# Order of work and of loads changed in a hybrid decoder layer: the first tile by weight rows, squares and additions spread, casts moved

### What is the reference?

```python
mod = c @ w_ada + b_ada;  shift, scale, gate = split(mod, 3)
h = rmsnorm(x, g_pre) * (1 + scale) + shift
p = h @ w_in                       # val | glu | zA | u | v | zB | gA | gB, 1024 columns each
a = p.val * sigmoid(p.glu)
y = causal_depthwise_conv(a, width 31) + conv_b
y = silu(layernorm(y)) * silu(p.zA);          y_a = y @ w_conv_out
s = tril(w_s) @ layernorm(gelu(p.v)) + b_s    # per head, in chunks of 128 positions
y_b = (gelu(p.u) * s * silu(p.zB)) @ w_sgu_out
merged = sigmoid(p.gA) * y_a + sigmoid(p.gB) * y_b
x = x + gate * (merged @ w_o);    out = rmsnorm(x, g_final)
```

### Which lines change?

The program of every engine is written in another order, and some work goes to another engine. Shapes and results are the same.

- **First tile.** Gate and val weights come as sixteen transfers of 128 rows x 1024 columns (512 KB, pieces of 4 KB in memory), each cast by one GpSimd instruction. `first_tile` runs eight jobs side by side in the eight banks, row block by row block, for gate and then for val. ScalarE's and VectorE's casts are gone. All eight sigmoids have their own sg buffer.
- **Loads.** x of tile 1 is loaded between the gate and the val rows, x of tile 2 after the val rows. Taps are loaded in tile 1 and built into Toeplitz blocks in tile 2 (before: tiles 3 and 4). The two vw loads go from tile 0 to tiles 5 and 6. One late cast goes to each of tiles 2 to 7 and of the eight groups (before: two in each of tiles 1 to 4, then one to group 2).
- **Gate bias.** It is loaded into gateb in tile 0, as one row among 127 of zeros, and enters the first accumulation; `gate_rows` becomes a copy.
- **Third stage.** `squares_at` spreads the squares and shortens their waits by one addition; GpSimd takes one `rstd` between additions. In tile 0 all eight u jobs come ahead of the statistics jobs. Piece n takes slot `SLOT[n]`.
- **Tail.** Of the last tile's four row blocks ScalarE and GpSimd finish two, after VectorE's residuals.

```diff
+SLOT = [(0, 2, 3, 1)[n % 4] for n in range(len(STREAM))]
+def squares_at(i, place):
+    if i == 0:
+        return {6: (0, 1), 7: (2,), 8: (3,), 9: (4,), 10: (5,), 11: (6,), 12: (7,)}.get(place, ())
+    return {3: (0, 1, 2, 3, 4), 4: (5,), 5: (6,), 6: (7,)}.get(place, ())
...
+            def first_tile(kind, cast0):
+                jobs = [None] * 8
+                for kc in range(8):
+                    on.wait_ge("pool_cast", cast0 + kc + 1)
+                    on.wait_ge(*h_ready(0, kc))
+                    for j in range(8):
+                        if kc == 0:
+                            jobs[j] = take(kind, 0, j)
+                        w = gluw[(0 if kind == "gate" else 1) + 2 * (j // 4)]
+                        last = pe.matmul(jobs[j][:, :], w[:, kc, (j % 4) * 128:(j % 4) * 128 + 128], h_strip(0, kc),
+                                         start=(kc == 0), stop=(kc == 7))
...
-                for j in range(8):
-                    if j >= 2:
-                        on.wait_ge("pool_s2", 7 * i + j - 1 if j > 2 else 7 * i + 1)
+                for j in squares_at(i, place):
+                    if j > 2:
+                        on.wait_ge("pool_s2", 7 * i + j - 2)
...
-                    if j == 3:
-                        squares(i)
+                    squares(i, j)
...
                     if kc == 0:
-                        dve.tensor_scalar(out=gateb[:, sl], in0=gt_f[0][:, sl], scalar1=col(C_C, 0), scalar2=None,
+                        on.wait_ge("ld_bgate", 16)
+                        dve.scalar_tensor_tensor(out=gateb[:, sl], in0=gt_f[0][:, sl], scalar=col(C_C, 0),
+                                                 in1=gateb[:, sl], op0=ALU.mult,
...
-            out_rows_of(NT - 1)
+            residual(NT - 1, 0)
+            residual(NT - 1, 1)
+            rank2 = residual(NT - 1, 2)
+            rank3 = residual(NT - 1, 3)
+            finish_rows(NT - 1, 2, rank2)
+            finish_rows(NT - 1, 3, rank3)
...
+            def cast_rows(n):
+                kc = n % 8
+                on.wait_ge("ld_gw%d" % n, 16)
+                src = gate_f[kc] if n < 8 else val_f[kc]
+                pool.tensor_copy(out=glu_all[:, n // 8:4:2, kc, :], in_=src[:, :, :]).then_inc(sem["pool_cast"], 1)
...
-                    for u in range(4):
-                        rstd(u, 5)
                 for j in range(1, 8):
+                    if i > 0 and j in (3, 5, 7):
+                        rstd((j - 3) // 2, 5)
...
+            for kc in range(8):
+                sp.dma_start(out=gate_f[kc].ap(), in_=win_rows(kc, "gate")).then_inc(sem["ld_gw%d" % kc], 16)
+            on.wait_ge("pool_cast", 4)
+            for u in range(4):
+                load_x(1, u)
+            for kc in range(8):
+                sp.dma_start(out=val_f[kc].ap(), in_=win_rows(kc, "val")).then_inc(sem["ld_gw%d" % (8 + kc)], 16)
+            on.wait_ge("pool_cast", 8)
+            for u in range(4):
+                load_x(2, u)
```

More of the change, by code:

```diff
@@ L70, in pe_order @@
             o += [("mod", 0, 3), ("mod", 0, 4)]
+        if i == 0:
+            o += [("gate", 0, j) for j in range(8)] + [("val", 0, j) for j in range(8)]
+            o += [("tr", 1, k) for k in range(8)]
+            continue
         o += [("gate", i, j) for j in range(4)] + [("val", i, j) for j in range(4)]
@@ L360, in tensor_program @@
             transposes(0, 7)
-            for i in range(NT):
+            def first_tile(kind, cast0):
[9 more added lines that the diff above has]
+                                         start=(kc == 0), stop=(kc == 7))
+                        if kc == 7:
+                            last.then_inc(sem["pe_" + kind], 1)
+            first_tile("gate", 0)
+            first_tile("val", 8)
+            for kc in range(8):
+                transposes(1, kc)
+            for i in range(1, NT):
                 if i == 2:
@@ L425, in tensor_program @@
                     in_proj("zb", i, j, w)
-                for j in range(7):
+                before = 8 if i == 0 else 7
+                for j in range(before):
                     in_proj("u", i, j, piece(i, "u", j // 4))
@@ L434, in tensor_program @@
                               stop=True).then_inc(sem["pe_stat"], 1)
-                in_proj("u", i, 7, piece(i, "u", 1))
+                for j in range(before, 8):
+                    in_proj("u", i, j, piece(i, "u", 1))
                 for j in range(8):
@@ L486, in scalar_program @@
                                func=AF.Copy).then_inc(sem["act_row"], 1)
-            for q in range(4):
-                cast_quarter(0, q)
             for kc in (0, 2, 4, 6):
@@ L600, in scalar_program @@
                                    func=AF.Sigmoid).then_inc(sem["act_ga"], 1)
+            for u in range(2):
+                on.wait_ge("pool_rstd", 4 * NT + 32 + 4 * (NT - 1) + u + 1)
+                act.activation(out=xf_[u][:, :], in_=xf_[u][:, :], func=AF.Copy,
+                               scale=rstd1[u]).then_inc(sem["act_fin"], 1)
         def vector_program(dve):
```

191 lines of the change are left out of this document (91 added, 100 removed).

### What does the profiler show before the change?

The page is one execution under the profiler, slowest core; times in us unless marked ns, Lnnn a source line. Parts: engine busy times, 40 slices in busy tenths (PEclk is TensorE's granted clock), DMA queues, the critical chain, the costliest instruction groups (busy, mean ns, idle before and its releaser), DMA issues.

```text
span 1554.2 us, 21059 instructions; the slowest of 8 cores (1536.9 to 1554.2 us)
## 1 busy us (share of the span) xinstructions
PE 1384.0 (89%) x6630; PEld 652.4 (42%) x6630; DVE 770.1 (50%) x1300; ACT 574.1 (37%) x900; POOL 340.8 (22%) x307
## 2 busy tenths in 40 slices
PE   5786978999999969979989998997997998999896
PEld 1333534555556424434433443443443443344342
DVE  5234517523555435356366356454545636635645
ACT  0343424437677444234225114314423422511430
POOL 0111104105666122032032022012203203202201
PEclk9798998999999979989999998998998999999898
DMA  9998998585654534553562473355454356247332
GB/s 299 239 193 185 199 201 161 149 175 134 152 135 118 179 119 158 195 190 135 185 248 98 147 261 145 137 201 189 151 190 190 136 185 249 97 147 258 149 137 108
DMA packets 111260, 268.99 MB, mean 173 GB/s; under 512 B 5808, under 2 KB 73776, under 8 KB 93744
## 3 DMA queue, kind: packets, MB, share of 16 engines
q1 hardware_dynamic: 77616, 242.47, 45.0%
q0 software_dynamic: 16640, 16.78, 9.4%
q10 hardware_dynamic: 16896, 8.39, 1.9%
HBM read 248.75 MB, written 50.33 MB: 192 GB/s over the span
## 4 chain that ended last, share of the span: by engine, by line
PE 60%; DVE 10%; DMA 9%; issue 6%; POOL 6%; ACT 5%; SPq 2%; DVEq 0%; POOLq 0%; ACTq 0%
PE ps L291 32%; PE ps L298 7%; PE ps L444 6%; PE ps L397 6%; PE ps L327 5%; DMA sb_gw_f<-w_in 4%; POOL sb_S L1003 4%; DMA sb_gt_f<-b_gate_bc 2%; PE ps L407 2%; DVE sb_S L795 2%; ACT sb_sq L559 2%; DMA scr_a<-sb_aTs 2%; DVE sb_xf L813 1%; PE ps L283 1%; SPq L1021 1%
## 5 line engine op out<-in xcount | busy, mean ns | idle before, releaser
L291 PE MATMUL ps<-sb_hT,sb_wb 128*128 128x512 bf16 x2560 | 604.2, 392 | 63.4 <-ACT sb_sg L570 59.3
L291 PEld LDWEIGHTS ps<-sb_hT,sb_wb 128*128 128x128 bf16 x2560 | 256.5, 101 | 389.8 <-issue 107.9
L913 POOL TENSOR_TENSOR sb_small<-sb_small 128x1 f32<-128x1 f32 x96 | 75.5, 787 | 867.4 <-DVE sb_small L622 763.2
L291 PE MATMUL ps<-sb_hT,sb_gluw 128*128 128x512 bf16 x1024 | 235.2, 389 | 17.4 <-DVE sb_gateb L677 10.0
L291 PEld LDWEIGHTS ps<-sb_hT,sb_gluw 128*128 128x128 bf16 x1024 | 102.2, 100 | 140.6 <-issue 32.1
L785 DVE TENSOR_TENSOR sb_s<-sb_s,sb_sg 128x512 bf16<-128x512 bf16 x128 | 56.9, 466 | 178.8 <-ACT sb_sg L570 135.6
L1008 POOL TENSOR_TENSOR sb_t32a<-sb_ys,sb_meanB 128x512 f32<-128x512 bf16 x64 | 79.7, 1256 | 218.9 <-DVE sb_rstdB L867 191.6
L444 PE MATMUL ps<-sb_s,sb_wb 128*128 128x512 bf16 x512 | 120.9, 379 | 0.0
L298 PE MATMUL ps<-sb_ys,sb_wb 128*128 128x512 bf16 x512 | 120.9, 379 | 0.0
L397 PE MATMUL ps<-sb_wb,sb_hT 128*128 128x512 bf16 x512 | 120.9, 379 | 0.0
L896 DVE TENSOR_TENSOR sb_mbt<-ps,sb_sg 128x512 bf16<-128x512 f32 x64 | 44.3, 692 | 142.9 <-PE ps L298 142.9
(11 more groups left out here) (96 smaller groups left out, 1369.5 us busy)
## 6 DMA issues: line engine op xcount, KB each, us to landing
sb_wb<-scr_w SPq DMA_DIRECT2D x128, 1024.0 KB, 6.4
sb_xn<-x SPq DMA_DIRECT2D x32, 512.0 KB, 19.5
sb_xf<-x SPq DMA_DIRECT2D x32, 512.0 KB, 8.0
out<-sb_xf SPq DMA_DIRECT2D x32, 512.0 KB, 3.6
scr_w<-w_in POOLq DMA_DIRECT2D x10, 1024.0 KB, 32.3
sb_ada<-w_ada SPq DMA_DIRECT2D x8, 1024.0 KB, 20.5
sb_gw_f<-w_in SPq DMA_DIRECT2D x4, 2048.0 KB, 41.2
scr_a<-sb_aTs SPq DMA_DIRECT2D x16, 512.0 KB, 16.5
```

The lines of the kernel that those rows point to most:

```text
L291: last = pe.matmul(b[:, :], w[:, kc, (n % 4) * 128:(n % 4) * 128 + 128], h_strip(i, kc), start=(kc == 0), stop=(kc == 7))
L913: pool.tensor_tensor(out=rstd1[k][:, :], in0=tmp1[k][:, :], in1=neghalf[:, 0:1], op=ALU.pow).then_inc(sem["pool_rstd"], 1)
```

### How fast was the old version?

| | us |
|---|---|
| three runs, median (lowest to highest) | 1556.53 (1553.6 to 1558.72) |
| the profiled execution | 1555.98 |
| its span on the slowest core | 1554.2 |
| TensorE busy, share of the span | 1384.0, 89% |
| VectorE busy | 770.1, 50% |
| ScalarE busy | 574.1, 37% |
| GpSimd busy | 340.8, 22% |

### Did it help?

Run time went down by 7.5%.

The changed kernel takes 1439.22 and 1442.42 us beside 1557.62 (median) of the kernel before: a ratio of 0.925, with a 95% interval of [0.921, 0.929]. In a later series it took 1442.78 (median of six), 0.926 [0.922, 0.930]. The forecast was 1420. The profiled execution took 1439.22, its span 1437.7 on core 7; TensorE is busy for 94% of it, where it was 89%.

A forecast was written before the change was run, and what follows sets the result against it. TensorE was taken as busiest, so its idle time and slow-clock matmuls could be won. 31 + 17 - 1 + 12.5 + 76 + 0 = 135.5 off 1555.98 gave 1420 us, range 1398 to 1445.

The forecast's parts named there:

- the large term: Third stage, tiles 1 to 7: 76 us won, the largest amount in the sum.
- First tile and loads: First stage: tile 1 starts near 84, tile 2's transposes at 104 to 105 instead of 135.1; 31 us won, 20 to 34.
- The rival of 249 GB/s: First stage: that rate sets val's end, tile 2's transposes come at 111 to 115, 1427 to 1431 us; chance 0.15.
- Gate bias: First stage: bias enters at the start, so stops of 10.01 and 4.39 and slow matmuls go; 17 us won, 12 to 19.
- the moved casts: First and second stage, with the taps: GpSimd blocks VectorE operations that read two SBUF tensors; 1 us lost, 0 to 6.
- Third stage, tile 0: Earlier slot and moved squares remove waits, but the statistics job comes 7 to 11 us late; 12.5 won, 2 to 17.
- The table loads between square and Gelu: Third stage, tile 0: either no table load or ten of 1.28 us; none was assumed.
- Tiles 1 to 7: Third stage: the 7.12 us stop goes, the statistics job still waits; 10.8 us won each, 76 in all, 55 to 91.
- The first rival: Third stage: the stop moves to the statistics job, VectorE becomes the bound; seven tiles win 55, 1441 us; chance 0.18.
- Tail: Last tile: VectorE loses two finish_rows, GpSimd's product blocks small statistics; 0 us, within 2.5 either way.
- The fourth rival: Whole kernel: without pauses on eight cores TensorE gets less than full clock; 1600 us at mean 0.88; chance 0.02.

The follow-up runs named there:

- e5: The kernel before with only the gate bias changed: loaded ahead of the sums, no load of it in tile 3; ratio 0.995 [0.993, 0.998].
- e2: The kernel before with only the fourteen late casts spread as in the changed kernel; 1552.42 and 1553.82 us.
- e1: The changed kernel with its fourteen late casts put back where the kernel before has them; 1450.99 us, ratio 0.927 [0.924, 0.931].
- e4: The changed kernel with two late casts in each of tiles 1 to 5, none in 6 and 7, one in each of the first four groups; 1452.84 us, 0.929.
- e7: The changed kernel with v weights in tiles 1 and 2 and late casts re-placed, none in tile 7 or the last group; 1439.50 us, 0.919 [0.915, 0.923].
- e3: The kernel before with only the third stage changed (squares, rstd, place of tile 0's statistics job); 1472.92 us, ratio 0.940 [0.937, 0.944].

### Why the prediction came out as it did

The direction and the large term were right, and 1439 lies in the range; 1420 was too low by 19. By its steps, the medians of the table beside the terms:

- **First tile and loads, 31 forecast, 22.2 measured.** The timeline agrees with the mechanism: tile 1 at 84.6 against 84, tile 2's transposes at 106.9 against 104 to 105 on the profiled core. No run undoes the first tile or the loads alone, so this term is read from the timeline and not tested, nor is it split between the two. The size was off mostly because the baseline, 135.1, was the latest of eight cores: their median goes from 128.4 to 106.2. The rival of 249 GB/s fell: the transposes came ahead of 111, and the last val row at 77.1 and not at 82.
- **Gate bias, 17 forecast, and the moved casts, 1 lost.** Here the cause was wrong, and that the sum came near was luck. From tile 2's transposes to the stage's end the changed kernel wins 19.5 us (215.5 to 196.0), near 17 - 1, but the bias alone wins 7.0 (e5, 208.5), the casts' move alone 17.3 (e2, 198.2), and with the casts put back the changed kernel, new bias and all, wins nothing there (e1, 216.5). I read the releaser of a wait (VectorE's gate sums) as its cause; the cause was the full queue in which the bias, x and aT all stood, 35.2 us for the bias where e2 needs 9.8. The DMA share of 1.00 to 1.07 could be read from the trace of the kernel before. The 4.39 were not behind the bias either: they follow VectorE's two products of 13.36 us beside GpSimd's Toeplitz blocks, which the change moves to tile 2.
- **The cost of the casts in their new place** was missed with it. I counted GpSimd's blocking of VectorE and not the transfers. e2: 6.6 lost in the second stage and 8.7 in tile 0. With the v weights beside two casts R is waited for as well: 5.1 us against 1.6 without a wait (medians); e4 and e7 remove that. By the table the casts' move alone nets 16.1 - 6.6 - 8.7 = 0.8 us won, where 1 lost was forecast: near as a sum, by luck, and wrong in its three parts. The table is not that exact: e2's two times lie 7 to 16 us below the kernel before in their series.
- **Third stage, tile 0, 12.5 forecast, 3.8 measured.** The edit itself is worth 8.5 (e3), 11.9 (e1 against before) or 12.5 (changed against e2). The late casts take 8.7 of it, by the landing of ys (26.4 us into the stage against 17.6 in e1). I had named them and ys, and given them no row. The table loads between square and Gelu, which I had set at none without a row, did not come: five squares stand among the eight Gelu of tile 0 after, with one load of 1.28 us ahead of the first Gelu.
- **Tiles 1 to 7, 76 forecast, 81.0 measured** (81.5 in e3): 11.6 each for 10.8. The statistics job comes as worked out. TensorE does not wait for its high part in tile 3, and 1.76 us for the low one:

```profile
874.94 1.15 ACT L569 ACTIVATE sb_hilo<-sb_S 128x512 bf16<-128x512 f32 x2 [1.86 <-DVE sb_S L816]
875.72 0.38 PE L457 MATMUL ps<-sb_hilo,sb_ones_bf 128*128 128x512 bf16 x1
877.85 0.38 PE L459 MATMUL ps<-sb_hilo,sb_ones_bf 128*128 128x512 bf16 x1 [1.76 <-DVE sb_hilo L826]
```

  The first rival, that the stop only moves there, would have won 55; it fell.
- **Tail, 0 forecast**: from the last output jobs to the span's end 25.7 us on the profiled core, 26.0 before.
- **The fourth rival**, less than full clock under eight dense cores, fell: the mean granted clock of a core is 0.979 to 0.985, higher than the 0.946 to 0.955 before. By the rule of the Trainium skill that the prediction cited ("TensorE: Matmul & The Clock Gate", Seeing it yourself, 13/16) the time would have been near 1720, by the prediction's estimate; no execution compared here shows that clock.

Corrected by the runs, the sum of 135.5 becomes: 8.8 less for the first tile, 10.6 less for the second stage and 8.7 less for tile 0, 3.5 more between tile 2's transposes and the first stage's end and 5 more for the seven tiles: 115.9.

### What carries over to other kernels?

The instruction that releases a wait need not be its cause: when several different waits stand in one stretch, look whether one full queue holds all of them, since repairing one of them (e5) shows the next. Work that is moved takes its transfers along; cost these at both ends, beside what is stored and loaded there. And take a baseline from all cores, not from the slowest one alone.
